# Condition, shift and norm vectors loaded as rows and turned; half of the modulation product moved from VectorE to TensorE

## The diff under test

`c`, the shift and scale parts of `b_ada`, and `g_pre` are loaded as 8, 16 and 8 rows of 128 elements into one tile of 32 rows, ahead of the identity and of x, and turned by one transpose on TensorE; VectorE copies the columns out of PSUM. The last four row blocks of `w_ada` are no longer added by VectorE: `modulate(m)` multiplies each of them with its column of `c_act` on TensorE and accumulates in the same PSUM bank, so it has 8 + 4 x 8 one-column matmuls. Two of the four evictions of the second half of the features (6 and 7) go from VectorE to ScalarE.

```diff
@@ -59,10 +59,10 @@
 
 
 WHOLE = 4
-ADA_GROUPS = (((4, 5), (6, 7)), ((4, 5, 6), (7,)))
-
-EVICT_V = ((4, 5, 6, 7), (0, 1, 2, 3, 8, 9, 10, 11))
-EVICT_A = ((0, 1, 2, 3, 8, 9, 10, 11, 12, 13, 14, 15), (4, 5, 6, 7, 12, 13, 14, 15))
+COLS = 64
+
+EVICT_V = ((4, 5), (0, 1, 2, 3, 8, 9, 10, 11))
+EVICT_A = ((0, 1, 2, 3, 8, 9, 10, 11, 6, 7, 12, 13, 14, 15), (4, 5, 6, 7, 12, 13, 14, 15))
 
 OUT_SLOT = {0: 3, 2: 6, 1: 7, 3: 8}
 
@@ -186,7 +186,8 @@
             ada_acc = sb("ada_acc", [P, 2 * D])
             h11, h21 = sb("h11", [P, KH, TG]), sb("h21", [P, KH, TG])
             square = sb("square", [P, D])
-            c_col, c_sig, c_act = sb("c_col", [P, KD]), sb("c_sig", [P, KD]), sb("c_act", [P, KD])
+            col_rows = sb("col_rows", [4 * KD, P])
+            c_sig, c_act = sb("c_sig", [P, KD]), sb("c_act", [P, KD])
             g_col, b_col = sb("g_col", [P, KD]), sb("b_col", [P, 2 * KD])
             mod, sc1, gs = sb("mod", [P, 2 * KD]), sb("sc1", [P, KD]), sb("gs", [P, KD])
             ss, rt, rstd_x = sb("ss", [P, NT]), sb("rt", [P, NT]), sb("rstd", [P, NT])
@@ -197,6 +198,7 @@
             tp = [ps(f"tp{j}", [P, TG]) for j in range(5)]
             vb = ps("vb", [P, KH, P])
             tp.append(vb[:, :, :].rearrange("p k t -> p (k t)"))
+            turned_cols = gb[1][:, COLS:COLS + 4 * KD]
             xt = [x_all[:, t, :] for t in range(8)]
             quarter = lambda ap: ap.rearrange("p (k t) -> p k t", t=TG)
             two = lambda a: quarter(x_all[:, a:a + 2, :].rearrange("p a n -> p (a n)"))
@@ -305,9 +307,10 @@
             start.append(sem("A_" + name))
             return start[-1]
 
-        first_in, cols_in, consts_in = sem_a("first_in"), sem_a("cols_in"), sem_a("consts_in")
+        first_in, cols_turned, consts_in = sem_a("first_in"), sem_a("cols_turned"), sem_a("consts_in")
         ones_set, c_ready = sem_a("ones_set"), sem_a("c_ready")
-        ada_in, ada_used, mod_summed = [sem_a(f"ada_in{j}") for j in range(KD)], sem_a("ada_used"), sem_a("mod_summed")
+        ada_in, ada_used, mod_summed = [sem_a(f"ada_in{j}") for j in range(WHOLE)], sem_a("ada_used"), sem_a("mod_summed")
+        ada_half_in = [[sem_a(f"ada_half_in{m}_{y}") for y in range((KD - WHOLE) // 2)] for m in range(2)]
         mod_ready = sem_a("mod_ready")
         x_in = [sem_a(f"x_in{t}") for t in range(8)]
         squared, rooted, inverted, xn_ready = (sem_a(n) for n in ("squared", "rooted", "inverted", "xn_ready"))
@@ -649,19 +652,18 @@
                 sp.wait_ge(ready, i + 1)
                 sp.dma_start(yT[i // 4, :, chunk:chunk + 2, i % 4 * P:(i % 4 + 1) * P], src[:, :, :]).then_inc(done, 16)
 
-            sp.dma_start(c_col[:, :], c.rearrange("a (k p) -> p (a k)", p=P), allow_slow_non_contiguous=True).then_inc(first_in, 16)
+            sp.dma_start(col_rows[0:KD, :], c.rearrange("a (k p) -> (a k) p", p=P)).then_inc(first_in, 16)
+            sp.dma_start(col_rows[KD:3 * KD, :], b_ada[:, 0:2 * D].rearrange("a (k p) -> (a k) p", p=P)).then_inc(first_in, 16)
+            sp.dma_start(col_rows[3 * KD:4 * KD, :], g_pre.rearrange("a (k p) -> (a k) p", p=P)).then_inc(first_in, 16)
             sp.dma_start(ident[:, :], consts["ident"]).then_inc(first_in, 16)
             for t in range(4):
                 load_x(0, t)
-            sp.dma_start(b_col[:, :], b_ada[:, 0:2 * D].rearrange("a (k p) -> p (a k)", p=P), allow_slow_non_contiguous=True).then_inc(cols_in, 16)
-            sp.dma_start(g_col[:, :], g_pre.rearrange("a (k p) -> p (a k)", p=P), allow_slow_non_contiguous=True).then_inc(cols_in, 16)
 
             def load_ada(k):
                 sp.dma_start(ada[k][:, :], ada_v[:, k, 0:2 * D]).then_inc(ada_in[k], 16)
 
             def load_ada_half(m, k):
-                group = [k in ks for ks in ADA_GROUPS[m]].index(True)
-                sp.dma_start(ada_half(ada[k], m), ada_half(ada_v[:, k, 0:2 * D], m)).then_inc(ada_in[WHOLE + 2 * m + group], 16)
+                sp.dma_start(ada_half(ada[k], m), ada_half(ada_v[:, k, 0:2 * D], m)).then_inc(ada_half_in[m][(k - WHOLE) // 2], 16)
 
             for k in range(WHOLE):
                 load_ada(k)
@@ -1042,7 +1044,7 @@
             def high_h(j, kk):
 
                 if j in (0, 1, 5):
-                    act.wait_ge(*evicted(0, {0: 3, 1: 7, 5: 15}[j]))
+                    act.wait_ge(*evicted(0, {0: (1, 3), 1: (5, 7), 5: (13, 15)}[j][kk]))
                 else:
                     act.wait_ge({2: t2_made, 3: t1_made, 4: t3_made, 6: t4_made}[j], kk + 1)
                 a(parts(h_hi[j], kk), operand_part(j, kk), ACT.Copy).then_inc(h_hi_ready, 1)
@@ -1162,8 +1164,8 @@
                     act.wait_ge(o_done, i)
                 a(tok[:, :, :], b6[:, :, :], ACT.Copy).then_inc(tok_ready, 1)
 
-            act.wait_ge(first_in, 32)
-            a(c_sig[:, :], c_col[:, :], ACT.Sigmoid).then_inc(c_ready, 1)
+            act.wait_ge(cols_turned, 1)
+            a(c_sig[:, :], turned_cols[:, 0:KD], ACT.Sigmoid).then_inc(c_ready, 1)
             act.wait_ge(ones_set, 3)
             for t in range(8):
                 root_x(0, t)
@@ -1178,6 +1180,8 @@
             for q in (10, 11):
                 evict(0, q)
             act.wait_ge(mod_ready, 2)
+            for q in (6, 7):
+                evict(0, q)
             for kk in range(2):
                 high_h(1, kk)
             for q in range(12, 16):
@@ -1550,7 +1554,9 @@
                 stt(yh[:, :, :], rs[:, :, :], norm_h[:, :], sgate[i % 2][:, :, :], ALU.mult, ALU.mult).then_inc(fin_done, 1)
 
             dve.wait_ge(c_ready, 1)
-            link(tt(c_act[:, :], c_col[:, :], c_sig[:, :], ALU.mult))
+            nc.vector.tensor_copy(b_col[:, :], turned_cols[:, KD:3 * KD])
+            link(nc.vector.tensor_copy(g_col[:, :], turned_cols[:, 3 * KD:4 * KD]))
+            link(tt(c_act[:, :], turned_cols[:, 0:KD], c_sig[:, :], ALU.mult))
             for t in range(4):
                 norm_x(0, t)
 
@@ -1562,19 +1568,10 @@
                     dve.wait_ge(ada_used, k)
                     stt(ada_acc[:, :], ada[k][:, :], c_act[:, k:k + 1], ada_acc[:, :], ALU.mult, ALU.add).then_inc(ada_used, 1)
 
-            def add_ada_half(m, k):
-
-                group = [k in ks for ks in ADA_GROUPS[m]].index(True)
-                if k == ADA_GROUPS[m][group][0]:
-                    dve.wait_ge(ada_in[WHOLE + 2 * m + group], 16 * len(ADA_GROUPS[m][group]))
-                dve.wait_ge(ada_used, k + m * (KD - WHOLE))
-                stt(ada_half(ada_acc, m), ada_half(ada[k], m), c_act[:, k:k + 1], ada_half(ada_acc, m), ALU.mult, ALU.add).then_inc(ada_used, 1)
-
             def finish_mod(m):
 
                 pair = lambda ap: ap.rearrange("p (s k) -> p s k", s=2)[:, :, KH * m:KH * m + KH]
                 rows_m = slice(KH * m, KH * m + KH)
-                dve.wait_ge(cols_in, 32)
                 dve.wait_ge(mod_summed, m + 1)
                 link(tt(pair(mod[:, :]), pair(gb[m][:, 0:2 * KD]), pair(b_col[:, :]), ALU.add))
                 link(ts(sc1[:, rows_m], mod[:, KD + KH * m:KD + KH * m + KH], 1.0, None, ALU.add))
@@ -1583,22 +1580,17 @@
             for k in range(WHOLE):
                 add_ada(k)
                 norm_x(0, 4 + k)
-            for k in range(WHOLE, KD):
-                add_ada_half(0, k)
             low(0)
             finish_mod(0)
-            for k in range(WHOLE, KD - 1):
-                add_ada_half(1, k)
             for kk in range(2):
                 low_h(0, kk, 0, operand_part(0, kk))
-            add_ada_half(1, KD - 1)
             for n in range(1, LEAD):
                 low(n)
             for kk in range(2):
                 t1(0, kk)
             finish_mod(1)
             dve.wait_ge(mod_ready, 2)
-            for q in range(4, 8):
+            for q in (4, 5):
                 evict(0, q)
             for kk in range(2):
                 low_h(1, kk, 0, operand_part(1, kk))
@@ -1778,13 +1770,23 @@
                     last = nc.tensor.transpose(tp[TURN_BANK[half][q]][:, y * P:(y + 1) * P], xt[4 * g + y][:, k * P:(k + 1) * P], ident[:, :])
                 last.then_inc(turned, 1)
 
+            def turn_columns():
+                nc.tensor.transpose(turned_cols, col_rows[:, :], ident[0:4 * KD, 0:4 * KD]).then_inc(cols_turned, 1)
+
             def modulate(m):
 
-                pe.wait_ge(ada_used, KD + m * (KD - WHOLE))
-                pe.wait_ge(ones_set, 3)
-                for s in range(2):
-                    for y in range(KD * s + KH * m, KD * s + KH * m + KH):
-                        last = mm(gb[m][:, y:y + 1], ada_acc[:, y * P:(y + 1) * P], ones[:, :], start=True, stop=True)
+                columns = [KD * s + KH * m + y for s in range(2) for y in range(KH)]
+                pe.wait_ge(ada_used, WHOLE)
+                if m == 0:
+                    pe.wait_ge(ones_set, 3)
+                for y in columns:
+                    mm(gb[m][:, y:y + 1], ada_acc[:, y * P:(y + 1) * P], ones[:, :], start=(y == columns[0]), stop=False, skip_group_check=True)
```

(9 more changed lines are left out.)

## The program it belongs to

```python
c_act = silu(c)                                   # c: (1, 1024)
mod = c_act @ w_ada[l] + b_ada[l]                 # (1024) x (1024, 3072)
shift, scale, gate = split(mod, 3)
h = rmsnorm(x, g_pre[l]) * (1 + scale) + shift    # x: (1, 2048, 1024)
p = h @ w_in[l]                                   # (2048, 1024) x (1024, 8704)
# ... four mixers on parts of p, a merge and an output projection follow
```

## The kernel as it stood

| | before |
|---|---|
| time, median of 3 runs | 2415.39 us (2414.78 to 2415.46) |
| span of the profiled execution | 2412.4 us |
| TensorE matmul busy | 2249.7 us (93%) |
| VectorE busy | 1481.6 us (61%) |
| ScalarE busy | 1121.4 us (46%) |
| GpSimd busy | 849.3 us (35%) |
| TensorE matmul busy, 0 to 14 us | 0.00 us |
| TensorE matmul busy, 120 to 140 us | 20.00 us |

### Its profile

How to read it: one execution, slowest core, us unless ns; L and a number is a source line. 1 busy time by engine, 2 the same in 40 slices (tenths; PEclk the granted TensorE clock), 3 DMA queues, 4 the chain that set the end, 5 groups by cost and what they waited for, 6 DMA issues and landing times. The chain is left out here.

```text
span 2412.4 us, 35099 instructions
## 1 busy us (share of the span) xinstructions
PE 2249.7 (93%) x11572; PEld 1862.3 (77%) x11572; DVE 1481.6 (61%) x2645; ACT 1121.4 (46%) x2386; POOL 849.3 (35%) x739
## 2 busy tenths in 40 slices
PE   3698999998999999998999999999999978899998
PEld 3586788887777778786888888878888856787886
DVE  6675777857888885313766667445555436375671
ACT  4553566645445444323666566433434334344351
POOL 1223333335566563200222223123424306363453
PEclk7899999999999999999999999999999989999999
DMA  7699888768877777988565655497877775465561
GB/s 265 245 360 352 280 256 271 246 240 307 271 249 260 254 246 273 344 260 271 166 182 172 176 175 166 152 288 233 248 243 245 221 262 214 156 235 191 186 228 61
DMA packets 344859, 569.98 MB, mean 236 GB/s; under 512 B 31472, under 2 KB 217200, under 8 KB 339824
## 3 DMA queue, kind: packets, MB, share of 16 engines
q1 hardware_dynamic: 310416, 443.04, 54.5%
q10 hardware_dynamic: 34272, 124.80, 16.4%
HBM read 336.53 MB, written 236.45 MB: 238 GB/s over the span
## 5 line engine op out<-in xcount | busy, mean ns | idle before, releaser
L1765 PE MATMUL gb<-h_hi,w_both 128*128 128x512 f32 x1904 | 786.6, 413 | 65.2 <-DVE o L1301 34.2
L1767 PE MATMUL gb<-h_hi,w_both 128*128 128x512 f32 x1904 | 755.3, 397 | 0.0
L1766 PE MATMUL gb<-h_lo,w_both 128*128 128x512 f32 x1904 | 753.7, 396 | 0.0
L1765 PEld LDWEIGHTS gb<-h_hi,w_both 128*128 128x128 f32 x1904 | 364.9, 192 | 149.6 <-issue 75.7
L1767 PEld LDWEIGHTS gb<-h_hi,w_both 128*128 128x128 f32 x1904 | 364.1, 191 | 80.8
L1766 PEld LDWEIGHTS gb<-h_lo,w_both 128*128 128x128 f32 x1904 | 366.0, 192 | 66.7
L996 ACT ACTIVATE o<-gb 128x512 f32<-128x512 f32 x272 | 161.7, 595 | 377.5 <-PE gb L1767 316.1
L860 POOL TENSOR_TENSOR C_prob<-C_prob,C_cf 128x512 f32<-128x512 f32 (+3 forms) x160 | 160.5, 1028 | 465.5 <-DVE C_cf L1409 461.3
L1061 ACT ACTIVATE C_prob<-C_sc,C_negm 128x512 f32<-128x512 f32 (+3 forms) x320 | 198.7, 622 | 223.5 <-DVE C_negm L1387 212.7
L1301 DVE TENSOR_TENSOR o<-gb,o 128x512 f32<-128x512 f32 x204 | 140.1, 687 | 225.4 <-PE gb L1767 214.0
L1291 DVE TENSOR_TENSOR w_both<-w,w_both 128x512 fp32r<-128x512 f32 x170 | 151.0, 889 | 106.7 <-ACT w_both L973 106.2
(11 more groups left out here) (235 smaller groups left out, 3752.9 us busy)
## 6 DMA issues: line engine op xcount, KB each, us to landing
wS_scratch<-w_both SPq DMA_DIRECT2D x238, 512.0 KB, 3.9
w_both<-wS_scratch ACTq DMA_DIRECT2D x238, 512.0 KB, 4.3
w<-in_w_in_dram SPq DMA_DIRECT2D x68, 512.0 KB, 5.5
gT_scratch<-o SPq DMA_DIRECT2D x128, 256.0 KB, 4.7
D_gate<-gT_scratch SPq DMA_DIRECT2D x32, 1024.0 KB, 4.9
pT_scratch<-o SPq DMA_DIRECT2D x80, 256.0 KB, 4.4
D_wm_stage<-wm_scratch SPq DMA_DIRECT2D x32, 640.0 KB, 6.0
C_qt<-qB_scratch SPq DMA_DIRECT2D x128, 128.0 KB, 3.5
```

The costliest lines, as they stand in the source:

```text
L1765: mm(to, hi[:, k, :], h_hi[j][:, k, :], start=(fresh and k == 0), stop=False, skip_group_check=True)
L1766: mm(to, hi[:, k, :], h_lo[j][:, k, :], start=False, stop=False, skip_group_check=True)
L1767: last = mm(to, lo[:, k, :], h_hi[j][:, k, :], start=False, stop=(k == KH - 1), skip_group_check=True)
```

## On the chip

Change in run time: +0.53%.

The changed kernel took 2428.73 us (median of 4 runs, 2425.3 to 2431.19) against 2415.43 us before (4 runs, 2414.78 to 2419.82): 13.3 us more. The ratio is 1.0053, with a 95% interval of 1.0041 to 1.0066, so it is slower.

A forecast was written before the change was run, and what follows sets the result against it. The prediction held that TensorE's products wait for the first 60 us, so a delayed start reaches the end. Modulation 13 us later, less about 1.5 us and perhaps a little more, gave about +11 us: 2426 us, range 2415 to 2431.

The forecast's parts named there:

- The weights come about 2.5 us earlier: At the start: loads as rows free SyncE's queue, so VectorE ends its fourth block near 26.8 us instead of 29.34.
- Forty matmuls take 17.9 us, the first half is 4.8 us later: First modulation half on TensorE: forty one-column matmuls at 0.45 us each, ending at 44.7 us against 39.94.
- The turns between the halves stay as they are, and end near 51.6 us: Between the modulation halves: evictions and six turns unchanged, ending some 7 us after the first sums, near 51.6 us.
- The second batch takes 15 to 17.9 us, and the second half is ready near 68.5 us: Second modulation half on TensorE: forty more matmuls, ready near 68.5 us against 55.64, 13 us later.
- The faster stretch after the turns: In the second half's matmuls: a stretch at the faster clock would make them 15 us, 17.9 without it.
- Splitting the evictions and VectorE's lighter load give 1.5 us or more back: After the modulation: evictions on two engines give about 1.5 us back, VectorE's lighter load perhaps a little more.
- The rival, a clock that the long batches lift to full: Both modulation halves: about 0.24 us a matmul, forty 9.6 us, kernel end near 2412 us; no separate chance given.

## Looking back

### Why the prediction was right, and where it missed

The main cause of the outcome: the last four row blocks of the modulation weights became 64 one-column float32 matmuls on TensorE, 32 in each half, and they cost 0.43 us each at a granted clock of 0.50, 13.8 us for the four half blocks of the first half. VectorE did the same in about 1.3 us per half block, 5.33 us for the four. All of it lies on the path to the first products. With the sums put back on VectorE alone the kernel took 2412.11 us, below the 2416.67 us of the kernel before on that chip, where the change in full has 12.8 us more by its ratio (0.53% of 2415.43); with half of the added matmuls left out, and two weight blocks missing in the modulation, the products started 14.0 us earlier, 0.44 us for each.

In what follows, a batch is all one-column matmuls of one `modulate(m)`, eight before and forty after. The second half of the modulation is ready when `gs` is written for m = 1. Product 10 is the input projection's product number 10, counted from 0; in both kernels TensorE waits about 9 us before it and is then busy for 40 us without a gap.

Point by point:

- **The weights come about 2.5 us earlier.** Right. VectorE ended its fourth block at 27.01 us instead of 29.34, since the load of `g_pre` no longer holds SyncE for 5.50 us. With the columns loaded by element again the first batch moved back by 2.0 us. The first weights were issued 5.7 us earlier (4.25 against 9.95 us), and only 2.3 us came of it; the DMA engines were busy from 4 to 10 us in both kernels (share 1.04 before, 0.98 after).
- **Forty matmuls take 17.9 us, the first half is 4.8 us later.** Right: 17.23 us, and 44.29 against 39.94 us, 4.35 us later. Such a matmul carries one column but loads a 128x128 tile of weights first, in two instructions. The profile has 64 of these loads for the 32 new matmuls, in 13.77 us, 0.215 us each, which is all of their time (13.79 us). With 64 columns moved instead of one the batch took 17.33 us, no longer, so it is the loads that set the price. The Trainium skill states in "TensorE: Matmul & The Clock Gate", LDWEIGHTS (loading the stationary operand), that a load's time goes by the tile's columns; its formula gives 107 ns for 128 columns. The trace has 117 ns at a clock of 1.00 (1.87 us for 16), a tenth more, and 215 ns at 0.50, twice as much, for float32; the measurement decides.
- **The turns between the halves stay as they are, and end near 51.6 us.** Nearly so: the second batch began at 50.93 us.
- **The second batch takes 15 to 17.9 us, and the second half is ready near 68.5 us.** A little too large: 14.54 us, and 66.07 us. The faster stretch after the turns was foreseen: it covered the first eight matmuls, which took 1.84 us, and a few more. VectorE's lighter load gave 0.8 us here: ready came 0.60 us behind the batch, where it came 1.39 us behind in the kernel before, and 1.39 again with the sums back on VectorE.
- **Splitting the evictions and VectorE's lighter load give 1.5 us or more back.** This step failed for the split. The modulation was ready 10.4 us later, products 2 to 4 started 10.7 us later, product 10 11.2 us later, so nothing was given back behind it. ScalarE did start the next operand sooner after the modulation, 1.6 us behind it (67.67 after 66.07) where it was 3.1 us (58.74 after 55.64). But TensorE came late: it ran product 0 and four turns right behind the long batch, product 0 at 0.50 to its end in 5.3 us where it had taken 4.2, and began product 1 at 72.34 us, though its operand was finished at 71.1. The four evictions behind those turns began at 71.32 us with 1.64 us of ScalarE idle for TensorE; in the kernel before they had begun at 60.65 us, right behind ScalarE's own work. The wait had changed sides. The other runs bear this out. Product 2 started 9.3 us behind these four evictions in all six kernels (9.28 to 9.32 us). The evictions began 5.01 us behind ready before and 5.25 in the changed kernel. With the sums back on VectorE product 0 ran at 0.50 too, ScalarE waited 0.89 us for TensorE, and they began 4.50 us behind. With 64 columns moved, where the clock was 1.00 and TensorE on time, they began 3.52 us behind: there the 1.5 us came, and 1.3 of them were left at product 10 (55.64 us behind ready, before 56.94). So the term had its size in the run in which TensorE wasn't late. No run undid the split alone.
- **The rival, a clock that the long batches lift to full.** It would have halved the price of a matmul. It did not come: 0.50 all through the first batch, and a fall to 0.50 at 53.7 us within the second. That the clock is part of the price was shown by moving 64 columns in each matmul, where the second batch kept 1.00 and took 9.04 us, and the kernel took 2418.23 us.

The forecast was 2426 us for +11, and 2428.73 came. The modulation was ready 2.6 us sooner than reckoned (10.4 us late instead of 13), and the 1.5 us and more of the give-back did not come: these two errors nearly cancelled, so the 11.2 us at product 10 are so near the forecast in part by luck. They leave 2 us to the measured 13.3. They arose in the long rest of the kernel: from product 10 to the end the profiled executions took 2299.8 us before and 2304.6 us after, and 2301.0 to 2303.0 us in the four other kernels that were run, in no order that goes with their beginnings. The mean clock of the whole was 0.971 before and 0.964 after. What moved it in that part stays open; it is within what one kernel shows from run to run (2425.3 to 2431.2 us).

### What to carry to other kernels

Before moving a sum of products to TensorE because it is the engine for products, price each matmul by its weight load at the clock that it will be granted there, not by its useful work: here 32 matmuls of a vector with 128x128 float32 tiles took 13.8 us, all of it loads, while VectorE multiplied and added the same four half blocks in 5.3. An engine that is idle now, because it waits for the very chain that is being changed, is not free. And a shorter list of work on one engine is a gain only if that engine is the last to arrive: the split evictions gave 1.5 us where TensorE was on time, and nothing where it was late. Look at who waits for whom once more with the delay put in.

### What the runs showed of the hardware

- Batches of one-column float32 matmuls left the granted clock at 0.50 through 17.23 us of unbroken work, and it fell from 1.00 to 0.50 within a batch of them, with TensorE busy throughout.
- The same batch with 64 columns moved was no slower at 0.50 (17.33 us) and did not lift the clock either, but when it began at 1.00 it kept it: 9.04 us of work at 1.00. In this run the same matmuls held the faster clock and did not bring it. Why is not shown.
- A 128x128 float32 weight load took 215 ns at a granted clock of 0.50 (13.77 us for 64) and 117 ns at 1.00 (1.87 us for 16).
- The load of 1024 floats one by one onto 128 partitions, behind a like one of 2048, held SyncE's queue for 5.50 us; as 8 rows of 128 floats the same vector took 0.32 us to issue, and one transpose of 0.31 us turned all three vectors.
